# Delta-rule tail and merge projections: state decay in four pieces, small products between projection matmuls, outer products beside the merges

### Which function is being tuned?

```python
proj = jnp.einsum('btd,de->bte', h, P['w_in'])          # ends in the merge gates, 2 x 2048 columns
# DeltaNet, one sample token: decay, read, outer-product update
S = S * exp(g);  v_new = beta * (v - k @ S)
o = q @ S + (q . k) * v_new;  S = S + outer(k, v_new)
o = _rmsnorm(o, P['dn_norm_w']) * jax.nn.silu(z)
g_nsa, g_dn = jnp.split(jax.nn.sigmoid(merge), 2, axis=-1)
mixed = g_nsa * (o_nsa @ w_br_a) + g_dn * (o_dn @ w_br_b)
ada = c @ w_ada + b_ada                                 # modulation, 48 tiles of 256 columns
```

### What does the change do?

Before, the decay multiplied each 128x4096 state half after the products; now it is done in four 128x2048 pieces while the level products run, in place, before the products read the states. The 64 small products are issued two at a time between the matmuls of the fifth merge projection, with the prompt norm's sums and broadcasts among them; the norm's square root and reciprocal act on 8 rows instead of on 128 partitions. The late merges split their input before the first weights, take turns in slots 3 and 2, and use six quarter buffers for the upper parts. The eight outer-product steps stand behind quarters of the first three merges. The first five late merges have no modulation tile beside them, the last six have two each (in slots 0 and 1).

```diff
+ADA_BESIDE = 12
+FIRST_WITH_ADA = N_MERGE_LATE - ADA_BESIDE // 2
+MERGE_QUARTERS = 6
 # SyncE
+            load_merge(0)
             sp.wait_ge(S["delta_ready"], 5)
             sp.dma_start(O["p_delta"], Yb).then_inc(S["s2_stored"], 16)
+            load_merge(1)
+            load_merge(2)
             for m in range(2):
                 sp.wait_ge(S["smp_new"], m + 1)
                 sp.dma_start(O["s_delta"][m], ring[:, m, :]).then_inc(S["smp_stored"], 16)
+                load_merge(3 + m)
...
+            for i in range(ADA_BESIDE // 2):
+                for s in range(2):
+                    load(s, 21 + i, I["w_ada"][N_ADA1 + 2 * i + s])
+                load_merge(FIRST_WITH_ADA + i)
 # TensorE
+            for n in range(2 * KT):
+                if n == 4:
+                    spread_sums()
+                if n == 18:
+                    spread_roots()
...
+                for m in (2 * n, 2 * n + 1):
+                    mm = pe.matmul(bank[0][:, 2 * m:2 * m + 2], ring[:, m // 32, m % 32 * P:(m % 32 + 1) * P], kq[:, m, :],
+                                   start=True, stop=True)
...
+                mm = pe.matmul(bank[2 + j][:, 0:NT], slot_kt(2)[:, k, j * P:(j + 1) * P], hT[:, k, :], start=(k == 0), stop=(k == KT - 1))
...
+            def beside_merge(m, c):
+                place = 4 * m + c
+                if place == 0:
+                    sample_turn()
+                if place == 1:
+                    sample_sums()
+                if 2 <= place < 10:
+                    sample_outer(place - 2)
+                if m >= FIRST_WITH_ADA and c < 2:
+                    ada_reduce(c, N_ADA1 + 2 * (m - FIRST_WITH_ADA) + c)
...
+            for m in range(N_MERGE_LATE):
+                if m == FIRST_WITH_ADA:
                     pe.wait_ge(S["smp_new"], 2)
+                if m >= FIRST_WITH_ADA:
+                    for s in range(2):
+                        ada_main(s, 21 + m - FIRST_WITH_ADA, PAGED[s])
                 late_merge(m)
 # VectorE, in the level loop
+                if 1 <= n < 5:
+                    scale_state(n - 1)
 # VectorE, behind the state update of the prompt
+            for n in range(1, 9):
+                dve.wait_ge(S["smp_outer"], n)
                 if n < 8:
+                    outer_operand(n)
+                m = n - 1
...
+                ins = dve.tensor_tensor(s0, s0, psum[:, b:b + 2, :], ALU.add)
...
+                merge_rest((n + 3) // 4, (n + 3) % 4)
```

More of the change, by code:

```diff
@@ L64 @@
 N_ADA1 = 30
-LAST_ADA = [(2, 26), (3, 26), (0, 27), (1, 27), (2, 27), (3, 27)]
+LAST_ADA = [(0, 27), (1, 27), (2, 26), (3, 26), (2, 27), (3, 27)]
+ADA_BESIDE = 12
 N_MERGE = 32
@@ L204, in build_program @@
         egl = sb("egl", [P, H])
[L205 to L208, removed]
+        smp = {n: work[:, 4224 + 64 * i:4288 + 64 * i] for i, n in enumerate(("k0", "k1", "s0", "s1", "eg", "bb", "prod", "qk", "vn", "kc"))}
+        kq = work[:, 4224:4352].rearrange("p (m c) -> p m c", c=2)
+        sks = work[:, 4352:4480].rearrange("p (m c) -> p m c", c=2)
+        ktok, vtok = work[0:64, 4864:4992], work[0:64, 4992:5120]
+        smp_std, smp_square = smp["eg"], smp["bb"]
+        o_row = rows2[:, 1, 0:SEQ]
+        o_square = PR[:, T_DNK:T_DNV, 0:SEQ]
         vdiag = work[0:64, 5120:6144].rearrange("p (m n) -> p m n", m=8)
@@ L260, in dense_hi, with merge_place, merge_top_part @@
             return quarter_hi[0][:, c, :] if part == 0 else quarter_hi[1 + c // 2][:, c % 2, :]
+        merge_h_lo = overlay("merge_h_lo", arena, T_END * NT, [P, KT, NT])
+        merge_quarter = [overlay("mq_hi0", CK, 0, [P, 2, SLOT // 4]), overlay("mq_hi1", hT, 0, [P, 4, SLOT // 4])]
+        def merge_place(m):
+            return (2 if m % 2 else 3), 20 + (m + 1) // 2
+        def merge_top_part(m, c):
+            q = (4 * m + c) % MERGE_QUARTERS
+            return merge_quarter[0][:, q, :] if q < 2 else merge_quarter[1][:, q - 2, :]
         early_x = ckflat[:, 3 * NT:3 * NT + 1024].rearrange("p (b j n) -> p b j n", b=2, j=2)
@@ L282, in build_program @@
             vn_mm vn_evac o_mm o_evac state_mm state_evac
-            s2_stored z_silu smp_rows smp_kq smp_mm smp_evac smp_vn smp_diag smp_outer
+            s2_stored z_silu smp_rows merge_used smp_kq smp_mm smp_evac smp_vn smp_diag smp_outer
             smp_new smp_stored dn_out merge_hi merge_lo o_top o_split x_again br_done x1_done keys_in pq_evac key_mm scores_in best_sub best_exp
@@ L401, in _, with load_merge @@
             load(2, 20, I["w_in"][T_END // 2 + N_MERGE_EARLY])
-            load(3, 20, I["w_ada"][N_ADA1])
+            def load_merge(m):
+                s, use = merge_place(m)
+                load(s, use, I["w_in"][T_END // 2 + N_MERGE_EARLY + 1 + m])
+            load_merge(0)
             sp.wait_ge(S["delta_ready"], 5)
             sp.dma_start(O["p_delta"], Yb).then_inc(S["s2_stored"], 16)
+            load_merge(1)
+            load_merge(2)
             for m in range(2):
@@ L413, in _ @@
             sp.wait_ge(S["stored"], 16 * 5)
[L415 to L423, removed]
+            for i in range(ADA_BESIDE // 2):
+                for s in range(2):
+                    load(s, 21 + i, I["w_ada"][N_ADA1 + 2 * i + s])
+                load_merge(FIRST_WITH_ADA + i)
             for n, (s, use) in enumerate(LAST_ADA):
-                load(s, use, I["w_ada"][N_ADA1 + 12 + n])
+                load(s, use, I["w_ada"][N_ADA1 + ADA_BESIDE + n])
             with sp.Fori(0, 2) as i:
@@ L929, in _ @@
             mm.then_inc(S["state_mm"], 1)
-            pe.wait_ge(S["smp_kq"], 1)
[L932 to L939, removed]
@@ L940, in _, with spread_sums @@
-            pe.wait_ge(S["smp_vn"], 1)
-            pe.wait_ge(S["o_evac"], 2)
[L942 to L948, removed]
+            def spread_sums():
+                pe.wait_ge(S["hn_sq"], 5)
+                pe.wait_ge(S["smp_kq"], 2)
+                for h in range(H):
+                    pe.matmul(bank[1][0:H, 0:SEQ], cst("onecol")[:, 13 - h:13 - h + H], o_square[:, h, :], start=(h == 0), stop=(h == H - 1))
+                pe.matmul(bank[1][:, SEQ:SEQ + 64], ones[:], smp["prod"], start=True, stop=True).then_inc(S["hn_sum"], 1)
@@ new lines, in spread_roots @@
+            def spread_roots():
+                pe.wait_ge(S["hn_done"], 5)
+                pe.wait_ge(S["delta_ready"], 5)
+                for h in range(H):
+                    mm = pe.matmul(bank[4 + h // 2][:, h % 2 * SEQ:h % 2 * SEQ + SEQ], ident[0:H, h:h + 1].broadcast_to((H, P)), o_row,
+                                   start=True, stop=True)
+                mm.then_inc(S["hn_sum"], 1)
+            pe.wait_ge(S["smp_kq"], 1)
+            pe.wait_ge(S["o_evac"], 2)
+            pe.wait_ge(slot_full[2], 16 * (21 - PAGED[2]))
@@ new lines, in _ @@
+            pe.wait_ge(S["proj_evac"], T_END + 2 * N_MERGE_EARLY + 2)
+            for n in range(2 * KT):
[3 more added lines that the diff above has]
+                    spread_roots()
+                if n % KT == 0:
+                    pe.wait_ge(S["smp_rows"], n // KT * 2 + 3)
+                for m in (2 * n, 2 * n + 1):
+                    mm = pe.matmul(bank[0][:, 2 * m:2 * m + 2], ring[:, m // 32, m % 32 * P:(m % 32 + 1) * P], kq[:, m, :],
+                                   start=True, stop=True)
+                if n == 2 * KT - 1:
+                    mm.then_inc(S["smp_mm"], 1)
+                j, k = n // KT, n % KT
+                mm = pe.matmul(bank[2 + j][:, 0:NT], slot_kt(2)[:, k, j * P:(j + 1) * P], hT[:, k, :], start=(k == 0), stop=(k == KT - 1))
+                if k == KT - 1:
+                    mm.then_inc(slot_used[2] if j else S["proj_mm"], 1)
@@ new lines, in three_pass, with sample_turn @@
+            def three_pass(out, w, w_top, x, x_top, start, stop):
+                pe.matmul(out, w_top, x_top, start=start, stop=False)
+                pe.matmul(out, w, x_top, start=False, stop=False)
+                return pe.matmul(out, w_top, x, start=False, stop=stop)
+            def sample_turn():
+                pe.wait_ge(S["smp_vn"], 1)
+                pe.transpose(bank[4][0:64, 0:P], smp["kc"], ident)
+                pe.transpose(bank[4][0:64, P:2 * P], smp["vn"], ident).then_inc(S["smp_mm"], 1)
@@ L949, in _, with sample_sums, sample_outer @@
+            def sample_sums():
+                pe.wait_ge(S["hn_sq"], 6)
+                pe.matmul(bank[7][:, 0:64], ones[:], smp_square, start=True, stop=True).then_inc(S["hn_sum"], 1)
+            def sample_outer(n):
                 pe.wait_ge(S["smp_diag"], n + 1)
@@ L953, in _ @@
                 mm.then_inc(S["smp_outer"], 1)
-            for n in (9, 10):
-                if n == 9:
-                    pe.wait_ge(S["smp_new"], 2)
-                head_sum(n, 4)
-            pe.wait_ge(S["hn_std"], 6)
-            def three_pass(out, w, w_top, x, x_top, start, stop):
-                pe.matmul(out, w_top, x_top, start=start, stop=False)
```

(198 more changed lines are left out.)

### Where does the old version spend its time?

How to read it: one execution, slowest core, us unless ns; L and a number is a source line. 1 busy time by engine, 2 the same in 40 slices (tenths; PEclk the granted TensorE clock), 3 DMA queues, 4 the chain that set the end, 5 groups by cost and what they waited for, 6 DMA issues and landing times.

```text
span 3094.4 us, 43200 instructions
## 1 busy us (share of the span) xinstructions
PE 2875.9 (93%) x16836; PEld 2444.4 (79%) x16836; DVE 1734.7 (56%) x2826; ACT 990.1 (32%) x1298; POOL 18.7 (1%) x21
## 2 busy tenths in 40 slices
PE   6999997887688698998999999999999999999998
PEld 3687776666576596998988888888888888888887
DVE  1365665315423533655289877776655666666665
ACT  1001014213120333333311455555333444444443
POOL 0000000000000000000000000000010000000000
PEclk9999998998796799999999999999999999999999
DMA  9877555563110678453444465656986878878884
GB/s 403 335 273 242 212 230 159 162 209 148 62 55 34 244 291 360 168 197 131 156 157 168 183 235 207 234 207 263 369 328 231 297 288 291 293 282 291 290 291 169
DMA packets 192824, 707.42 MB, mean 229 GB/s; under 512 B 21943, under 2 KB 137271, under 8 KB 156087
## 3 DMA queue, kind: packets, MB, share of 16 engines
q1 hardware_dynamic: 181030, 671.96, 58.4%
q10 hardware_dynamic: 9360, 16.85, 1.4%
q0 software_dynamic: 2304, 16.78, 1.4%
HBM read 662.82 MB, written 51.09 MB: 231 GB/s over the span
## 4 chain that ended last, share of the span: by engine, by line
PE 80%; DVE 9%; DMA 4%; SPq 4%; issue 2%; ACT 1%; DVEq 0%; ACTq 0%
PE psum L1117 13%; PE psum L1168 8%; PE psum L1167 8%; PE psum L1166 7%; PE psum L1118 6%; PE psum L1076 5%; PE psum L573 5%; PE psum L963 5%; PE psum L964 4%; PE psum L965 4%; DMA ring<-in_w_ada 2%; DVE xT L1680 2%; PE psum L1097 2%; DVE CK L1681 2%; PE psum L552 2%
## 5 line engine op out<-in xcount | busy, mean ns | idle before, releaser
L2178 DVE TENSOR_TENSOR w_lo<-ring,w_hi 128x1024 fp32r<-128x1024 f32 x464 | 545.1, 1220 | 196.0 <-ACT w_hi L1546 196.0
L1117 PE MATMUL psum<-h_both,w_hi 128*128 128x512 f32 x1664 | 593.1, 399 | 1.2 <-DVE h_both L2194 1.2
L1118 PE MATMUL psum<-h_both,w_lo 128*128 128x256 f32 x1664 | 466.0, 280 | 0.0
L1546 ACT ACTIVATE w_hi<-ring 128x1024 fp32r<-128x1024 f32 x464 | 451.8, 1045 | 32.5 <-ACT CK L1533 32.4
L1166 PE MATMUL psum<-w_hi,acts 128*128 128x512 f32 x1024 | 398.4, 389 | 0.0
L1168 PE MATMUL psum<-w_hi,acts 128*128 128x512 f32 x1024 | 398.4, 389 | 0.0
L1167 PE MATMUL psum<-w_lo,acts 128*128 128x512 f32 x1024 | 398.3, 389 | 0.0
L573 PE MATMUL psum<-hT,ring 128*128 128x264 f32 x1600 | 375.2, 396 | 6.5 <-DVE xT L1945 6.5
L1117 PEld LDWEIGHTS psum<-h_both,w_hi 128*128 128x128 f32 x1664 | 312.7, 188 | 79.4 <-issue 7.9
L573 PEld LDWEIGHTS psum<-hT,ring 128*128 128x128 f32 x1600 | 310.1, 195 | 67.3 <-DVE xT L1945 6.7
L1118 PEld LDWEIGHTS psum<-h_both,w_lo 128*128 128x128 f32 x1664 | 313.0, 188 | 0.0
(11 more groups left out here) (428 smaller groups left out, 3921.1 us busy)
## 6 DMA issues: line engine op xcount, KB each, us to landing
ring<-in_w_peer_u SPq DMA_DIRECT2D x64, 2048.0 KB, 8.1
ring<-in_w_peer_v SPq DMA_DIRECT2D x64, 2048.0 KB, 7.6
ring<-in_w_ada SPq DMA_DIRECT2D x48, 2048.0 KB, 12.6
ring<-in_w_in SPq DMA_DIRECT2D x42, 2048.0 KB, 8.5
arena<-gelu_scratch SPq DMA_DIRECT2D x64, 512.0 KB, 8.4
arena<-route_w SPq DMA_DIRECT2D x64, 512.0 KB, 9.4
ring<-in_cache_cmp SPq DMA_DIRECT2D x64, 256.0 KB, 3.5
ring<-in_cache_slc SPq DMA_DIRECT2D x128, 128.0 KB, 2.2
```

The source lines that it names most:

```text
L1117: pe.matmul(out, top[:, k, c], h2_both[:, :, k, 0:SEQ], start=k == 0, stop=False)
L1118: mm = pe.matmul(out[:, SEQ:2 * SEQ], rest[:, k, c], h2_hi[:, k, 0:SEQ], start=False, stop=k == KT - 1)
L1546: act.activation(w_hi[:, s % 2, cols], ring[:, s, cols], ACT.Copy).then_inc(S["expert_hi"], 1)
L2178: dve.tensor_tensor(w_lo[:, s, cols], ring[:, s, cols], w_hi[:, s % 2, cols], ALU.subtract).then_inc(S["expert_lo"], 1)
```

### What were the times without the change?

| | us |
|---|---|
| median of 3 runs (3090.88 to 3094.23) | 3093.07 |
| span of the profiled execution | 3094.4 |
| TensorE busy in the span | 2875.9 |
| VectorE busy | 1734.7 |
| ScalarE busy | 990.1 |
| first sample-state product starts | 928.05 |
| first late merge matmul starts | 1043.52 |
| first branch weight load is issued | 1210.11 |

### Did it help?

The kernel now needs 1.8% more time.

The kernel became slower: 3142.57 us (median of 4 runs, 3138.09 to 3152.55) against 3091.98 us before (3090.68 to 3094.23), a ratio of 1.0175 with a 95% interval of 1.0151 to 1.0198. The profiled execution has a span of 3150.7 us.

A forecast was written before the change was run, and what follows sets the result against it. It took TensorE to be limited by a serial tail of 115.5 us, not its own work. 72.5 us off the tail, less 17 for work moved into the merges and 9 of load waits, gave 46 saved: 3047 us, range 3024 to 3068.

The forecast's parts named there:

- The tail gets shorter: From first sample-state product to first merge matmul: interleaving products, projection and norm cuts 115.5 us to 43, saving 72.5 us.
- two thirds of their price: In the tail block: small products issued among wide ones cost two thirds of their 215 ns each.
- The state decay among the level products costs nothing: Decay moves into VectorE's idle time among the level products and should add no time.
- The outer products cost 16 us beside the merges, and 1 us of transposes and sums: Inside the merges: eight outer-product steps at 1.98 us add 16 us, transposes and sums about 1 us.
- 58 us (five times 11.6): First five late merges, without modulation tile: 11.6 us for each merge alone, before the outer-product work.
- The sum of the modulation work stays the same, and 15.6 us of loads lie beside 16.4 us of TensorE, with 9 us of waits in all: Last six merges, two modulation tiles each: three 2.1 MB loads at 403 GB/s against TensorE's work; 9 us charged for load waits.
- The strongest way to the other side: Last six merges at 300 GB/s and first three at clock 0.50, 28 us more each: about 3103 us; slower given 0.04.
- the forecast's terms for this (17 and 9): In the merges: 17 us added by outer products, transposes and sums, and 9 us by load waits.

### Why was the prediction wrong?

The forecast was 46 us faster; the kernel became 50.6 us slower (3142.57 against 3091.98 us). The main cause is a ring of waits in the last six merges, each of which now goes with two modulation tiles. ScalarE takes up the first quarter of the next merge tile before it copies the modulation sums that TensorE needs, VectorE has the same order, and the merge tile is queued behind two modulation tiles whose slots TensorE frees only at the start of the merge. One merge with its two modulation tiles, a round, took 34.2 us, and TensorE stood 73.5 us over five rounds waiting for that copy. With the modulation put first on ScalarE and VectorE, and nothing else changed, a round took 18.3 us and the kernel 3060.93 us, 82 us less than with the change as it was.

**The tail gets shorter: right, by less than forecast.** The stretch from the first sample product to the first late merge fell from 115.5 to 53.0 us, not to the 43 us that the forecast gave it. The norm's sums and broadcasts took 10.6 us of it instead of 8. The rest, small products and projection in turn, took 42 us instead of 35. The forecast had given the small products two thirds of their price; but for 29.5 of the 53 us the granted clock was 0.53, and a pair took 1.73 instead of 0.89 us.

**The state decay among the level products costs nothing: borne out as far as the traces go.** From the first group of level products to the last it took 47.3 us before the change and 47.3 us with it, though VectorE now does four decay pieces of 2.28 us in between. No run tested the decay by itself.

**The outer products cost 16 us beside the merges, and 1 us of transposes and sums: about right.** The profile has 15.8 us of them on TensorE, and the first five merges together took 77.5 us, 19.5 us more than the 58 us (five times 11.6) that the forecast gave them without this work.

**The sum of the modulation work stays the same, and 15.6 us of loads lie beside 16.4 us of TensorE, with 9 us of waits in all: the step that failed.** Both sizes were near: the three loads of a round took 18.1 us from the first issue to the last landing, and a round took 16.9 us when almost nothing waited. But the forecast counted only the larger of the two, as if they ran side by side, and 9 us for the six rounds together. They ran nearly in series, because the loads start when TensorE has read the modulation tiles and TensorE's copy comes only after the last of those loads. That costs about 89 us in five rounds (34.2 less 16.4 each). Of this 73.5 us are the wait itself; the rest fits the clock, which was granted at 0.51 for 6.8 us behind the wait that was looked at, so that TensorE was busy 19.6 us in a round instead of about 16.5. The order of work on ScalarE and VectorE stood in the diff and was not followed.

**The strongest way to the other side was named wrongly.** It was a slow memory path at 300 GB/s together with a slow clock in the first merges, and it ended at 3103 us. The memory path moved 185 GB/s because it was idle in turns; with the merge tile requested first and the modulation put first on both engines it gave 375 GB/s for the same tiles. The merges from 982.54 to 1060.01 ran at a granted clock of 0.98.

**With the ring open the rest of the sum holds.** With the merge tile requested first and the modulation put first on both engines, the kernel spent 193.3 us from the first late merge to the first branch load, 26.7 us more than before; the forecast's terms for this (17 and 9) make 26. Some of that agreement is chance: TensorE's waits in this stretch were 6.0 us, not 9, and only 1.7 us of them for loads, while the first five merges cost 19.2 us more than their 58, not 17. With 62.3 us saved in the block the whole gives 35.6 us, and 35.4 were measured (3053.37 against 3088.77 us beside it). What is then missing to the forecast 46 us is the tail's 10 us.

### What carries over to other kernels?

When work is moved beside other work, follow for one round what each engine does in its order, and ask of every wait whether an item that another engine needs now stands behind it. Two durations may be laid side by side only if neither start hangs on the other's end; otherwise they add, and with a ring the round costs their sum. Put what the next engine is waiting for ahead of what is prepared for the round after, on every engine that handles both: with ScalarE's order alone put right, a round still took 32.5 of the 34.2 us.

### What did the runs show of the hardware?

TensorE's granted clock fell in the middle of uninterrupted work. It was 1.00 (2.4 GHz) for 13 us of two-column products and projection matmuls in turn. It was 0.67 over the next 5.4 us, in which the broadcasts of the norm ran, and 0.50, the lower level of 1.2 GHz, for the 24.0 us of the same pairs that followed:

```profile
953.09:958.50 5.41, 5.41 (x18) 3.94 (x17) 0.00 (x0) 0.00 (x0) 0.00 (x0) 0.67 0.01 3
958.50:982.50 24.00, 24.00 (x85) 21.21 (x85) 5.14 (x6) 0.42 (x2) 0.00 (x0) 0.50 0.00 0
```

TensorE is shown busy for all of it, and the same pairs ran at either level. What made the clock fall was not tested. The block took 53.0 to 53.2 us in five profiled kernels.

A wait on TensorE cost more than its length: behind a stand of 14.7 us the merge ran at a granted clock of 0.51 for 6.8 us, with matmuls 0.22 us apart, and then at 1.00, with 0.12 us between them.
